# Sharing the low-part subtraction of the last 80 weight chunks between VectorE and GpSimd

## What was changed

Chunks behind the mixed stage (`m >= TAIL`) have their subtraction split by columns: VectorE makes columns 0 to 767, GpSimd columns 768 to 1023. Both start on the same semaphore, that of `w_hi`. TensorE and the reload of the slot wait for both. GpSimd takes its part at the head of each of its steps.

```diff
+TAIL = KV_CH + XV0 + 3 * KT
+LOW_D = 3 * CHUNK // 4
...
                     sp.wait_ge(ada_used if was == "ada" else lo_dve, j + 1)
+                    if was == "w" and j >= TAIL:
+                        sp.wait_ge(lo_pool, j + 1 - TAIL)
...
             def wait_lo(m):
                 pe.wait_ge(lo_dve, m + 1)
+                if m >= TAIL:
+                    pe.wait_ge(lo_pool, m + 1 - TAIL)
...
             def split_lo(m):
                 dve.wait_ge(hi_ready, m + 1)
-                n = wide(m)
+                n = wide(m) if m < TAIL else LOW_D
                 V.tensor_tensor(w_lo[:, m % SPLIT, 0:n], raw_of("w", m)[0][:, 0:n], w_hi[:, m % SPLIT, 0:n], ALU.subtract).then_inc(lo_dve, 1)
...
             for s in range(OWN_CH + 1):
+                m = KV_CH + AHEAD + s
+                if TAIL <= m < KV_CH + OWN_CH:
+                    pool.wait_ge(hi_ready, m + 1)
+                    G.tensor_tensor(w_lo[:, m % SPLIT, LOW_D:], raw_of("w", m)[0][:, LOW_D:], w_hi[:, m % SPLIT, LOW_D:], ALU.subtract).then_inc(lo_pool, 1)
```

More of the change, by code:

```diff
@@ L431, in build @@
         ada_used, hi_ready, lo_dve, gemm_used = sem("ada_used"), sem("hi_ready"), sem("lo_dve"), sem("gemm_used")
+        lo_pool = sem("lo_pool")
         x_in = [sem(f"x_in{n}") for n in range(4)]
```

## What the kernel has to compute

```python
h = rmsnorm(x, norm_pre) * (1 + scale) + shift
u = h @ w_in                       # all projections of both mixers and both merge gates
...                                # differential attention -> att, mLSTM -> hm
y_a = (att.reshape(B, T, D_ATT) * jax.nn.silu(z_a)) @ w_br_a
y_m = (jax.nn.sigmoid(o_m) * hm * jax.nn.silu(z_m)) @ w_br_m
y = (jax.nn.sigmoid(g_a) * y_a + jax.nn.sigmoid(g_m) * y_m) @ w_out
out = x + gate * rmsnorm(y, norm_post)
```

## The kernel as it stood

| | |
|---|---|
| time, median of 3 runs | 750.81 us (750.71 to 751.2) |
| the profiled execution, its own time | 751.83 us |
| its span on the slowest core (core 7) | 750.0 us (cores 741.3 to 750.0) |
| TensorE / VectorE / ScalarE / GpSimd busy over the span | 93% / 70% / 51% / 9% |
| VectorE busy from 640.0 to 662.9 us | 20.32 us |
| VectorE busy from 662.9 to 735.0 us | 62.72 us |
| TensorE busy from 662.9 to 735.0 us | 69.59 us |
| chain that ended last: TensorE, VectorE, DMA | 44%, 23%, 19% |

### Profiler output for the unedited kernel

One profiled execution on the slowest core, in us unless ns is written; L12 is line 12 of the kernel. 1 busy time (PEld: TensorE's weight loads), 2 busy tenths in 40 slices (PEclk: granted clock), 3 DMA queues, 4 the chain that ended last, 5 costly groups with the idle time before them and its releaser, 6 DMA issues.

```text
span 750.0 us, 11214 instructions; the slowest of 8 cores (741.3 to 750.0 us)
## 1 busy us (share of the span) xinstructions
PE 694.4 (93%) x4377; PEld 501.3 (67%) x4377; DVE 524.3 (70%) x812; ACT 385.2 (51%) x521; POOL 65.9 (9%) x72
## 2 busy tenths in 40 slices
PE   3688999999999999999989999989999899899995
PEld 2166788799888875465655655669999844555663
DVE  4356767774212145999699988877888876889886
ACT  2323323231212145756577776766666656757773
POOL 2071000000000030110210000002222000000000
PEclk9988999999999999999999999999999999999999
DMA  8999899983899499899999999995776899799994
GB/s 260 341 310 321 273 313 329 329 288 98 278 287 268 128 269 325 248 262 280 270 307 306 302 301 309 305 300 153 210 214 211 254 290 247 223 303 340 318 338 140
DMA packets 56838, 203.42 MB, mean 271 GB/s; under 512 B 6824, under 2 KB 7080, under 8 KB 56072
## 3 DMA queue, kind: packets, MB, share of 16 engines
q1 hardware_dynamic: 55056, 195.92, 84.3%
q0 software_dynamic: 1728, 6.78, 3.3%
HBM read 200.90 MB, written 1.77 MB: 270 GB/s over the span
## 4 chain that ended last, share of the span: by engine, by line
PE 44%; DVE 23%; DMA 19%; ACT 7%; issue 4%; SPq 2%; DVEq 0%; POOLq 0%; ACTq 0%; POOL 0%
PE bank L550 43%; DMA raw<-w_own 14%; DVE w_lo L1306 14%; DMA wide_slots<-w_ada 4%; ACT w_hi L1062 4%; DVE tmp L1605 1%; SPq L530 1%; ACT shrs L1062 1%; DVE ax_lo L1716 1%; ACT ax_hi L1062 1%; PE bank L574 1%; DVE mxs L1689 1%; ACT am_hi L1062 1%; DVE e_att L1686 1%; DVE negM L1450 0%
## 5 line engine op out<-in xcount | busy, mean ns | idle before, releaser
L1306 DVE TENSOR_TENSOR w_lo<-raw,w_hi 128x1024 fp32r<-128x1024 f32 (+1 forms) x269 | 314.6, 1197 | 84.7 <-ACT w_hi L1062 83.7
L1062 ACT ACTIVATE w_hi<-raw 128x1024 fp32r<-128x1024 f32 (+1 forms) x269 | 274.6, 1031 | 191.1 <-DMA raw<-w_own 84.2
L550 PE MATMUL bank<-w_hi,own_hi 128*72 128x512 f32 x272 | 114.3, 420 | 8.2 <-DVE w_lo L1306 7.1
L550 PE MATMUL bank<-w_lo,own_hi 128*72 128x512 f32 x272 | 107.8, 396 | 0.0
L550 PE MATMUL bank<-w_hi,own_lo 128*72 128x512 f32 x272 | 107.6, 396 | 0.0
L550 PE MATMUL bank<-h_hi,w_hi 128*128 128x256 f32 x448 | 94.8, 293 | 2.7 <-DVE h_lo L1358 2.7
L550 PE MATMUL bank<-h_lo,w_hi 128*128 128x256 f32 x448 | 91.4, 286 | 0.0
L550 PE MATMUL bank<-h_hi,w_lo 128*128 128x256 f32 x448 | 91.3, 286 | 0.0
L550 PEld LDWEIGHTS bank<-h_hi,w_hi 128*128 128x128 f32 x448 | 70.7, 193 | 22.3 <-issue 18.2
L550 PEld LDWEIGHTS bank<-h_lo,w_hi 128*128 128x128 f32 x448 | 70.9, 192 | 0.0
L550 PEld LDWEIGHTS bank<-h_hi,w_lo 128*128 128x128 f32 x448 | 70.6, 191 | 0.0
(11 more groups left out here) (316 smaller groups left out, 957.5 us busy)
## 6 DMA issues: line engine op xcount, KB each, us to landing
raw<-w_own SPq DMA_DIRECT2D x232, 512.0 KB, 6.6
raw<-w_ada SPq DMA_DIRECT2D x55, 512.0 KB, 9.6
wide_slots<-w_ada SPq DMA_DIRECT2D x41, 512.0 KB, 11.3
raw<-w_kv SPq DMA_DIRECT2D x21, 512.0 KB, 11.0
x_n<-x_t SPq DMA_DIRECT2D x4, 1040.0 KB, 11.6
raw<-x_tok SPq DMA_DIRECT2D x16, 256.0 KB, 5.4
wide_slots<-w_kv SPq DMA_DIRECT2D x7, 512.0 KB, 8.7
mask<-mask POOLq DMA_DIRECT2D x1, 1480.0 KB, 12.4
```

The source lines that it names most:

```text
L550: return nc.tensor.matmul(out, lhsT, rhs, start=start, stop=stop, skip_group_check=True)
L1062: return nc.scalar.activation(out, in_, func, **kw)
L1306: V.tensor_tensor(w_lo[:, m % SPLIT, 0:n], raw_of("w", m)[0][:, 0:n], w_hi[:, m % SPLIT, 0:n], ALU.subtract).then_inc(lo_dve, 1)
```

## Measured

The kernel needs nearly the same time, 0.48% more.

The changed kernel takes 1.0048 times the time of before, 95% interval 1.0029 to 1.0066: about 3.6 us more, on 750.81 us. (In some executions of any kernel here the cores of one half of the chip run at a lower clock and some per cent longer: the medians of 20 runs each, 755.61 and 753.15 us, hold such runs, and the ratios and mean spans of this document leave them out.) The profiled execution spans 754.4 us on its slowest core, 740.8 to 754.4 us over the cores.

The account below looks back on a forecast made before the run. It took the full DMA (662.9 to 735 us) and VectorE (640 to 662.9 us) as bounds; 5 to 13, 0 to 4, nothing and 0.45 us summed, with half of the other work hidden, to +11 us: 761 us, range 753.5 to 771.

Parts of the forecast that it names:

- The two engines take turns: Split w_lo subtraction: VectorE and GpSimd do not run side by side; each waits until the other has finished.
- The prices of the parts, 0.94 and 0.73 us: Split w_lo subtraction: VectorE's part falls from 1.2 to about 0.94 us; GpSimd's 256 columns cost about 0.73 us.
- A chunk costs both together, 1.67 us instead of 1.2: Each split chunk: both parts' durations add up, 0.94 + 0.73 = 1.67 us, where w_lo took 1.2 us.
- 46 chunks in the stretch where the DMA is full: 5 to 13 us longer: 662.9 to 735 us: chunks need 77 us against DMA's 72; VectorE's other 8.5 us hide only where they read PSUM.
- half of it hidden, as the forecast had it: VectorE's other work beside the subtractions: with half of it hidden, the forecast's sum is +11 us.
- From 640 to 662.9 us, where VectorE rather than the DMA was nearly full, 0 to 4 us longer: 640 to 662.9 us: 13 chunks need 21.7 us beside 5.4 us of other work, 0 to 4 us longer.
- From 598.5 to 640 us, nothing: 598.5 to 640 us: 20 chunks need 33 of 41.5 us, so no time is added.
- The strongest way to the other side, 748 us if the two overlapped: Before 662.9 us: VectorE's 13 subtractions shrink by a quarter, slots free some 3 us earlier, total 748 us; faster 6%.

## Review

### Why the prediction was right in its direction and too large

The main cause of the 3.6 us that the change cost is that VectorE's and GpSimd's subtractions do not read SBUF side by side, so that taking 256 of 1024 columns from VectorE made a chunk's low part later instead of earlier. Of two subtractions that start together, GpSimd's 256 columns end after 1.50 us, where they take 0.73 us alone and where VectorE made all 1024 columns in 1.22 us before. With GpSimd writing zeros in place of its subtraction, under the same waits and signals, VectorE's 768 columns never took over 0.96 us and the kernel took 748.1 us, 0.36% less than before, instead of 0.48% more. With the waits and signals alone, and all columns on VectorE, it took what it took before (ratio 0.9999).

- *The two engines take turns.* Right in kind. It was read from an operation of 0.17 us that took 1.19 us beside GpSimd's multiplications; in the changed kernel two subtractions for `pa_lo` took 1.64 us, and 0.82 us when GpSimd only wrote. The Trainium skill, "SBUF — State Buffer", section "SBUF: two separate sides", calls it an exclusive lock, for a VectorE operation with two SBUF inputs against a GpSimd operation that reads SBUF. The traces agree, also in that writes are left out of it: 308 memsets on GpSimd left the subtractions at 0.94 to 0.96 us. They differ in the length of the wait: by the section the one that comes second is blocked for the whole instruction of the other, but a pair that started together was ready about 0.2 us before the sum of its parts, and the measurement decides.
- *The prices of the parts, 0.94 and 0.73 us.* Right: 0.96 and 0.73 us.
- *A chunk costs both together, 1.67 us instead of 1.2.* This is the step that failed, by the size of the term: it measured 1.45 to 1.50 us. The durations overlap by about 0.2 us: a pair that starts together is ready after 1.50 us, and 17 in a row took 24.61 us, 1.45 us each. With half the columns each the pieces take 0.67 and 1.25 us alone and a row of nine 1.71 us each, again 0.2 us less than the sum.
- *46 chunks in the stretch where the DMA is full: 5 to 13 us longer.* Too large, by that term: 46 times 0.17 to 0.22 us are 8 to 10 us, and the 77 us that were to outlast the DMA's 72 are 67 to 69. With 1.45 us, 46 chunks need 66.7 us and VectorE's other work of 8.5 us brings 75.2, 3.1 us over the 72.1 of the DMA if none of it is hidden. With half of it hidden, as the forecast had it, the sum is 71.0 us and the loss nothing, so that term was mis-sized too, or the loss arises in single places that such a sum over a stretch does not see. With the split in only the last 45 chunks the kernel took 1.0049 times the time of before, some 3.7 us. That loss is shown; that VectorE's other work makes it is argued from the sum alone.
- *From 640 to 662.9 us, where VectorE rather than the DMA was nearly full, 0 to 4 us longer.* Right: the `ym` stage there (16 chunks) grew from 26.97 to 27.55 us. But the small number hides two large ones. With VectorE's part alone, and nobody making the 256 columns, the same stage took 24.97 us; the relief was worth 2.0 us and the turns took 2.6. One GpSimd part was held for 4.60 us there and TensorE waited 1.39 us for it.
- *From 598.5 to 640 us, nothing.* Right: the `ga` stage there took 38.0 us in all but one of the kernels and 38.1 with half the columns each; TensorE sets the pace (busy 41.44 of 41.50 us before).
- *The strongest way to the other side, 748 us if the two overlapped.* It did not come about, but its size, 2.8 us less than before, was about right: 0.36% or 2.7 us less with GpSimd only writing, 0.66% or 5.0 us less (1.8 us of uncertainty either way) with nobody making the 256 columns.

Open: the stage lengths of one profiled execution each grow by 1.4 us (0.58, 0.25 and 0.54), less than the 3.6 us of the ratio. The mean span of the eight cores over the runs grows by as much as the ratio says (748.3 us against 744.6), and by 2.6 and 1.2 us with only the last 45 or only the first 35 chunks shared, so the loss is not one of the slowest core alone, and single executions are too few to place it: `out` alone differs by up to 3.5 us from core to core. Which of `ya` and `out` holds the late loss is therefore not settled.

### What to carry to other kernels

Before work of VectorE is shared with GpSimd, ask what both read. Where VectorE's operation read two SBUF tiles and GpSimd's read SBUF, the pair cost nearly the sum of both (1.45 to 1.50 of 1.68 us), and the split took almost no load off VectorE. GpSimd's part could be had for nothing where it read nothing (memsets). VectorE's operations that read PSUM kept their time beside GpSimd, but whether such a pair pays was not tried. Then compare the period of the pair, with VectorE's other work per chunk added, to the stage's real pace (TensorE, DMA), stage by stage: the same split cost nothing in one stage, and 0.5% where the DMA had set the pace. And measure a pair started together rather than add two single durations, which here counted about 0.2 us of each pair twice.

### What the hardware showed that was not expected

The turns are not always fair. One engine can keep the other out for several instructions: one GpSimd part of 0.73 us lasted 4.60 us while VectorE made `w_lo`, `y` and two more `w_lo`, one behind the other, and with half the columns each one VectorE part of 0.67 us lasted 6.49 us while GpSimd made five of 1.24 us. Both happened on all eight cores. It is not a fixed rule: right behind the 4.60 us, with work ready on both engines, GpSimd's parts and the two `pa_lo` of VectorE went by turns.

What VectorE's operations on PSUM allow is not clear from these traces. `y`, which reads PSUM and one SBUF tile, left 0.5 us between two `w_lo`, and GpSimd did not come through in it. GpSimd's part ended 0.58 us after the last `w_lo`, beside `p_tmp`, which reads PSUM as well. In a pair that starts together GpSimd also ends 0.54 us after VectorE. But the part of GpSimd before the long one took 0.74 us beside VectorE's `att`, which reads PSUM too, and the long one had as much of `att` beside its start and did not finish.

Writes are not free in every case either. Where GpSimd only wrote, a copy on VectorE (128x128, SBUF to SBUF) that takes 0.22 us took 0.49 us on the two cores of eight on which it fell beside memsets.

In the `ym` stage with half the columns each, VectorE's one part took 5.8 us over its normal 0.67, and the chunks behind it waited. By its size this is most of the 8.4 us by which the stage grew. TensorE's lower clock there (0.86) is in the rest, and no run separates them.
